# Prompt attention of a hybrid decoder trunk: the selection's first five rounds ahead of the softplus, the rest behind it

### What does this kernel compute?

```python
# mixer A: every query keeps the 128 keys that the indexer scores highest (topk = min(256, 512 // 4))
def dsa_block(q, iq, iw, qpos, kidx, gather_kv, topk):
    s = jnp.einsum('bthd,bld->bthl', iq.astype(f32), kidx.astype(f32))
    score = jnp.einsum('bth,bthl->btl', iw.astype(f32), jax.nn.relu(s))
    admissible = jnp.arange(kidx.shape[1])[None, :] <= qpos[:, None]
    score = jnp.where(admissible[None], score, NEG)
    _, idx = lax.top_k(score, topk)
...
    p = jax.nn.softmax(logits, axis=-1)
    o = jnp.einsum('btjgn,btnjd->btjgd', p, v_sel.astype(f32))

# mixer B: stick-breaking attention, 4 heads
def stickbreak_block(q, qpos, k, v):
    z = jnp.einsum('bthd,blhd->bhtl', q.astype(f32), k.astype(f32)) * (HEAD_DIM ** -0.5)
    mask = (jnp.arange(k.shape[1])[None, :] < qpos[:, None])[None, None]
    log_keep = jnp.where(mask, jax.nn.log_sigmoid(-z), 0.0)
    after = lax.cumsum(log_keep, axis=3, reverse=True) - log_keep
    a = jnp.where(mask, jnp.exp(jax.nn.log_sigmoid(z) + after), 0.0)
    o = jnp.einsum('bhtl,blhd->bthd', a, v.astype(f32))
```

### Which lines change?

The softplus of mixer B becomes a local function. At t = 0 it is called behind the line that makes the bias. At t = 1, 2 and 3 it is called inside the selection's loop, ahead of round k = 5: rounds 0 to 4 run before it, rounds 5 to 15 behind it. The wait for the log term moves with it; the operations and their number stay the same.

```diff
-                    dve.wait_ge(*z_ln.nth(l, t))
-                    for i in range(NT):
-                        blk = B1[:, OFF[i]:OFF[i] + NPR - 128 * i]
-                        stt(blk, bblock(i), 0.0, blk, ALU.max, ALU.add, sp_done if i == NT - 1 else dve_own)
+
+                    def softplus():
+                        dve.wait_ge(*z_ln.nth(l, t))
+                        for i in range(NT):
+                            blk = B1[:, OFF[i]:OFF[i] + NPR - 128 * i]
+                            stt(blk, bblock(i), 0.0, blk, ALU.max, ALU.add, sp_done if i == NT - 1 else dve_own)
                     dve.wait_ge(*ix_mask.nth(l, t))
                     if w <= TOPK_P:
                         ts(score, score, NEG / 2, NEG, ALU.is_le, ALU.mult, bias_ready)
+                        softplus()
                     else:
-                        for _ in range(TOPK_P // 8):
+                        for k in range(TOPK_P // 8):
+                            if k == 5:
+                                softplus()
                             do(v_.max(M8[:, :], score))
                             do(v_.match_replace(score, M8[:, :], score, TAKEN))
                         ts(score, score, TAKEN / 2, NEG, ALU.is_gt, ALU.mult, bias_ready)
```

### Where does the old version spend its time?

The page is one execution under the profiler, slowest core; times in us unless marked ns, Lnnn a source line. Parts: engine busy times, 40 slices in busy tenths (PEclk is TensorE's granted clock), DMA queues, the critical chain, the costliest instruction groups (busy, mean ns, idle before and its releaser), DMA issues. The chain is left out here.

```text
span 2852.0 us, 40550 instructions
## 1 busy us (share of the span) xinstructions
PE 2437.0 (85%) x15956; PEld 2037.9 (71%) x15956; DVE 1468.5 (51%) x2259; ACT 904.1 (32%) x1288; POOL 263.3 (9%) x376
## 2 busy tenths in 40 slices
PE   6999487777999889999888994867689998999996
PEld 6658333334999889999884682333369997899896
DVE  3339454356444477773342485444564444777723
ACT  3022523332222344443220225332322224444421
POOL 0025132001000000000000252220010000000000
PEclk9999668677999999999999995686779999999998
DMA  4352100221222212222314420012212221222221
GB/s 157 127 187 76 37 0 11 81 67 67 89 84 87 81 60 97 90 92 83 107 60 151 154 75 32 1 42 72 67 60 89 89 82 67 79 93 90 90 88 61
DMA packets 85184, 229.85 MB, mean 81 GB/s; under 512 B 10498, under 2 KB 28034, under 8 KB 84354
## 3 DMA queue, kind: packets, MB, share of 16 engines
q1 hardware_dynamic: 72434, 204.16, 21.3%
q10 hardware_dynamic: 12560, 23.11, 2.4%
HBM read 216.68 MB, written 10.55 MB: 80 GB/s over the span
## 5 line engine op out<-in xcount | busy, mean ns | idle before, releaser
L477 PE MATMUL PS<-XH,WH 128*128 128x260 f32 x3616 | 753.5, 290 | 89.7 <-DVE WL L1264 44.1
L477 PE MATMUL PS<-XL,WH 128*128 128x260 f32 x3616 | 736.4, 285 | 5.3 <-issue 5.3
L477 PE MATMUL PS<-XH,WL 128*128 128x260 f32 x3616 | 735.9, 285 | 0.0
L477 PEld LDWEIGHTS PS<-XH,WH 128*128 128x128 f32 x3616 | 572.1, 192 | 98.8 <-issue 84.4
L973 ACT ACTIVATE WH<-R 128x1024 fp32r<-128x1024 f32 x270 | 286.0, 1059 | 1106.8 <-PE PS L477 920.8
L477 PEld LDWEIGHTS PS<-XL,WH 128*128 128x128 f32 x3616 | 565.3, 191 | 5.6 <-issue 5.6
L477 PEld LDWEIGHTS PS<-XH,WL 128*128 128x128 f32 x3616 | 565.0, 191 | 0.0
L1264 DVE TENSOR_TENSOR WL<-R,WH 128x1024 fp32r<-128x1024 f32 x240 | 295.0, 1229 | 419.8 <-ACT WH L973 419.2
L1240 DVE TENSOR_TENSOR S<-PS,RB 128x520 f32<-128x520 f32 x152 | 106.3, 700 | 274.0 <-PE PS L477 272.4
L477 PE MATMUL PS<-FR,WH 128*128 128x260 f32 x1024 | 186.9, 284 | 0.0
L477 PEld LDWEIGHTS PS<-FR,WH 128*128 128x128 f32 x1024 | 150.5, 190 | 0.1
(11 more groups left out here) (302 smaller groups left out, 2842.9 us busy)
## 6 DMA issues: line engine op xcount, KB each, us to landing
R<-w_up SPq DMA_DIRECT2D x88, 512.0 KB, 3.2
R<-w_gate SPq DMA_DIRECT2D x64, 512.0 KB, 3.2
R<-w_proj SPq DMA_DIRECT2D x58, 512.0 KB, 3.3
R<-v_c SPq DMA_DIRECT2D x128, 192.0 KB, 2.4
R<-w_down SPq DMA_DIRECT2D x44, 512.0 KB, 3.2
R<-k_c SPq DMA_DIRECT2D x72, 256.0 KB, 3.2
R<-k_c ACTq DMA_DIRECT2D x56, 256.0 KB, 3.6
R<-w_br SPq DMA_DIRECT2D x16, 512.0 KB, 3.2
```

What stands on the lines that cost most here:

```text
L477: i = mm(PS[:, bank + a, 0:HALF], p[:, w, k * 128:(k + 1) * 128], x[:, a * HALF:(a + 1) * HALF], start=first and p is WH and x is hi, stop ...
```

### What were the times without the change?

| | |
|---|---|
| median of the timed runs | 2859.1 us (2857.22 to 2859.16) |
| profiled execution: time, span | 2853.74 us, 2852.0 us |
| TensorE matmul busy | 2437.0 us (85%) |
| VectorE busy | 1468.5 us (51%) |
| ScalarE busy | 904.1 us (32%) |
| GpSimd busy | 263.3 us (9%) |
| granted TensorE clock, 541 to 587 us (t = 1, first layer) | 0.69 |
| granted TensorE clock, 587 to 633 us (t = 2) | 0.78 |
| granted TensorE clock, 633 to 650, 650 to 665, 665 to 673 us (t = 3) | 0.84, 0.72, 0.51 |

### What happened to the run time?

About level: a run takes 0.46% less time than it did.

| | before | changed |
|---|---|---|
| median, same session | 2859.16 us (17 runs) | 2846.56 us (17 runs) |
| ratio, 95% interval | | 0.9954 [0.9939, 0.9969] |
| profiled execution: time, span | 2853.74, 2852.0 us | 2845.68, 2844.0 us |
| mean granted TensorE clock of the span | 0.887 | 0.891 |
| busy PE / DVE / ACT / POOL | 2437.0 / 1468.5 / 904.1 / 263.3 us | 2431.2 / 1467.8 / 904.2 / 263.3 us |

The kernel got faster by 0.46%, 12.6 us between the medians, outside the forecast range. VectorE, ScalarE and GpSimd are as busy as before. TensorE does the same 15956 matmuls in 6 us less.

A forecast was written before the change was run, and what follows sets the result against it. The later of two chains, VectorE's rounds or B's chain, was taken to set each attention step's end. Gains sum to about 1.5 us a layer, 3 us over two layers: 2859.1 - 3 = 2856 us, range 2850 to 2861.

The forecast's parts named there:

- one term: Last attention step: logits of heads 2 and 3 start 1.2 us earlier; gain 1.0 to 1.5 us.
- Two chains meet: Attention loop: VectorE's rounds to the maxima and B's chain to its values; the later one sets the step's end.
- VectorE would be ready at about 669 us: Last attention step: after the change VectorE reaches the logits of heads 2 and 3 at about 669, B at 672.4.
- Steps with 128 and 256 keys gain nothing: First step has no rounds; in the second VectorE already waits 2.83 us for the logits: gain 0.
- The step with 384 keys gains 0 to 0.5 us: Third step: logits start 0.51 us behind B's values, the whole gap; the softplus slips by some tenths.
- the softplus slips by 1.7 us: Last attention step: five rounds take 7.6 us, end at 646.8; softplus starts then instead of at 645.1.
- B's values end 1.7 us later: Last attention step: B's chain slips with the softplus, so its values end at 672.4 instead of 670.7.
- The strongest way to slower: B's sums, last step: later start, more under low clock; 3 to 4 us more a layer, 2865 us; slower 0.08.
- A gain from the clock: Behind the attention loop: a clock that rises earlier could add some us of gain; no chance given.

### Why was the prediction wrong: one term was worth 4.1 us and not 1.2?

The forecast was 2856 us, 3 us faster, with a range from 2850 to 2861 us, from a gain of 1.2 us in the last attention step of each layer and some tenths in the step before it. Measured were 2846.56 us against 2859.16, 12.6 us or 0.46% faster (interval 0.31% to 0.61%).

**The main cause.** The last attention step (512 keys) got 4.1 us shorter in each of the two layers, 55.5 to 51.4 us, in two traces of either kernel. Two chains leave the softplus there and meet at the logits of heads 2 and 3. VectorE's chain was the later one by 2.9 us; five rounds of 1.52 us, done while it waited for the log term, made it shorter by 5.9 us. The other chain, that of mixer B on TensorE, became faster at the same time: its sums (the matmuls that add up the logs and the logits) took 10.45 us instead of 12.75, at a mean granted clock of 0.78 instead of 0.63, and its values 3.94 us instead of 4.53. Its end came 1.2 us earlier in the step, and it is now the later chain, by 1.85 us. Of the 4.1 us, 1.2 us are the schedule with B's times unchanged (2.9 us of lead less 1.7 us by which the softplus slipped), and 2.9 us (2.3 + 0.6) are B's matmuls under the higher clock. This split is worked out from the two traces; no run held the clock still.

**The faster chain of mixer B alone gave nothing.** With only the softplus held back by 1.8 us and no round moved, B's sums took 10.33 us, and the step was 1.0 us longer: 0.9998 of the time [0.9982, 1.0014]. With the rounds moved only in the two middle steps, the last step's sums fell to 9.64 us, and its logits of heads 2 and 3 still started 39.8 us into the step, waiting for VectorE. In the old order what the clock gives back can't reach the end of the step. With three rounds ahead instead of five, B's sums were not later and still took only 9.78 us, VectorE's chain was the later one, the logits started 4.55 us earlier, which is three rounds, and the kernel took 0.9959 of the time [0.9944, 0.9975]. The other side is not shown: no run has the rounds ahead and B's sums at their old speed. From the two chains it would be worth 1.2 us a layer with five rounds, and with three the 2.9 us of VectorE's lead, an estimate.

**Point by point.**
- Two chains meet, and the later one sets the start of the logits of heads 2 and 3, and with it the step's end: right for that start in every run. What follows it took 15.8 us before and after, as forecast, and 14.8 to 16.0 us in the other orders.
- VectorE would be ready at about 669 us on the clock of the old trace: mis-added. 673.6 less the five rounds' 7.6 and plus the slip of 1.7 is 667.7, and the trace has 667.7. It made no difference, since B's chain came later in the forecast as in the trace.
- Steps with 128 and 256 keys gain nothing: right, 0.0 us for both in both layers of the first trace. In the second trace of the changed kernel they took 0.7 us less and 0.5 us more in the second layer, with the clock at other moments.
- The step with 384 keys gains 0 to 0.5 us: right, 0.3 us.
- In the last step the softplus slips by 1.7 us: right, 1.72 us.
- So B's values end 1.7 us later, at 670.7 + 1.7 = 672.4 us on the clock of the old trace, and the step gains 1.0 to 1.5 us: this is the step that failed. It moved the start of B's matmuls and kept their durations, though three quarters of the sums (9.5 of 12.75 us) lay at 1.2 GHz. They ended 1.2 us earlier instead of 1.7 us later. The term was 4.1 us a layer and not 1.2.
- The strongest way to slower is a longer pause of TensorE that puts more of the sums under the low clock: the same mechanism with the sign wrong. The pause did grow, from 7.07 to 8.79 us, and the low clock behind it lasted 4.7 us instead of 9.5. A gain from the clock was named too, but behind the loop and without a price, where the sums inside the step, most of them at half speed, were what could be got back. (The sum of that way was off as well: 3 to 4 us more in each layer gives 2862 to 2864 us, not 2865.)

**What the loops don't hold.** The terms above and the 0.3 us of the step with 384 keys make 8.9 us over both layers; the loops were shorter by that in both traces of the changed kernel. The medians differed by 12.6 and 13.7 us in two sessions, with intervals whose lower ends are 8.9 and 7.7 us. Both sessions together put the gap at about 13 us, between 10 and 17 (an estimate, by drawing anew from the times on record), so that scatter alone hardly makes the other 4 us. Where they lie stays open. They can lie in loops that took another course in executions without a trace: in two of the other orders steps of the second layer that nobody had changed ran up to 2.5 us shorter and 1.5 us longer than in the kernel before. The stretches outside the loops scatter by more than 4 us: the time from the first loop's end to the second's start was 1217 to 1230 us in eight traces of six orders.

**The clock.** Why the clock rose when it did isn't settled. It is not the length of the pause alone: with pauses of 7.07 and 7.06 us, and the same start in the step, it rose 9.5 us behind the start of the sums in the old order and 3.2 us behind it with three rounds ahead. The Trainium skill, page "TensorE: Matmul & The Clock Gate", section "What's actually happening", says that the gate follows how busy TensorE has been of late, and that its measuring isn't reset by the kernel, so that the point of the change depends on where the matmuls fall. The traces agree in kind: with three rounds ahead, the step before was 0.5 us shorter, and the rise came 6 us earlier.

### What carries over to other kernels?

Where two chains meet, work out both from the rows, and then ask of each stretch of TensorE that moves at which clock it ran: a stretch at half speed is a term of its own that can come back when its start shifts by a microsecond or two. Filling an engine's wait is worth no more than its lead over the other chain, so a faster other chain raises the value of the fill; here the faster chain without the fill gave nothing. Fill no more than the wait holds: five rounds overran it by 1.7 us, three ended inside it, and with three the logits started 0.4 us earlier (B's sums took 9.78 us there and not 10.45). Where the forecast holds a stretch at the low clock, let the range reach as far down as that stretch at full speed would take it.

### What did the runs show of the hardware?

- The same 32 matmuls, back to back, took 12.75, 10.45, 10.33, 9.78 and 9.64 us, by the moment at which the granted clock went from 0.50 to 1.00. In the kernel before and in the changed one the pattern at the last step repeated in both layers and in two traces each, within 0.1 us. With five rounds ahead in the last step only, the two layers of one trace had 10.3 and 9.9 us.
- A later start shortened the work: 1.76 us later into the step, B's values ended 1.36 us earlier.
- Edits in one step moved the clock in later steps. With the order changed only in the middle steps, the untouched last step's sums went from 12.75 to 9.64 and 9.74 us in the two layers.
